# Swapping the operands of the conditioning products in a one-core hybrid encoder layer

**Profiler page.** One profiled execution on the slowest core, in us unless ns is written; L12 is line 12 of the kernel. 1 busy time (PEld: TensorE's weight loads), 2 busy tenths in 40 slices (PEclk: granted clock), 3 DMA queues, 4 the chain that ended last, 5 costly groups with the idle time before them and its releaser, 6 DMA issues.

```text
span 1941.6 us, 30282 instructions
## 1 busy us (share of the span) xinstructions
PE 1823.5 (94%) x11206; PEld 1728.7 (89%) x11206; DVE 979.6 (50%) x2263; ACT 584.8 (30%) x1115; POOL 473.9 (24%) x273
## 2 busy tenths in 40 slices
PE   7599999999989988889999969999999999999996
PEld 2498999999978887767999959999999999999996
DVE  1547888898155555555663344343434343434344
ACT  3345566631244444444320151010111111111112
POOL 0421222224211011111222232222222222222220
PEclk9699999999989898999999969999999999999998
DMA  7420124342342224654334101111111111111112
GB/s 276 127 60 23 56 91 117 94 126 88 114 105 59 68 50 91 171 144 134 101 114 154 34 22 44 44 43 43 43 43 43 43 43 43 43 43 43 43 43 92
DMA packets 179317, 153.40 MB, mean 79 GB/s; under 512 B 20240, under 2 KB 162016, under 8 KB 178688
## 3 DMA queue, kind: packets, MB, share of 16 engines
q1 hardware_dynamic: 175328, 137.31, 24.6%
q10 hardware_dynamic: 3920, 15.19, 1.9%
HBM read 127.34 MB, written 25.19 MB: 79 GB/s over the span
## 4 chain that ended last, share of the span: by engine, by line
PE 85%; DVE 6%; ACT 4%; issue 2%; DMA 2%; POOL 1%; SPq 0%; DVEq 0%; ACTq 0%; POOLq 0%
PE psum L791 65%; PE psum L1066 5%; PE psum L1084 3%; PE psum L1057 3%; PE psum L915 2%; PE psum L948 2%; PE psum L1029 1%; PE psum L1030 1%; PE psum L829 1%; DVE u_lo L1941 1%; DVE h_f L1558 1%; PE psum L1033 1%; DMA out<-y_out 1%; DVE score L1615 1%; DVE logit L1753 1%
## 5 line engine op out<-in xcount | busy, mean ns | idle before, releaser
L791 PE MATMUL psum<-h_hi,w_hi 128*128 128x362 f32 (+1 forms) x1440 | 477.9, 332 | 17.5 <-POOL h_lo L769 10.7
L791 PE MATMUL psum<-h_lo,w_hi 128*128 128x362 f32 (+1 forms) x1440 | 475.9, 330 | 0.0
L791 PE MATMUL psum<-h_hi,w_lo 128*128 128x362 f32 (+1 forms) x1440 | 475.0, 330 | 0.0
L724 POOL CAST w_hi<-w_raw 128x1024 fp32r<-128x1024 f32 x112 | 124.7, 1113 | 1024.5 <-PEq L795 828.8
L791 PEld LDWEIGHTS psum<-h_hi,w_hi 128*128 128x128 f32 x1440 | 273.0, 190 | 21.4 <-POOL h_lo L769 12.6
L726 POOL TENSOR_TENSOR w_lo<-w_raw,w_hi 128x1024 fp32r<-128x1024 f32 x112 | 275.7, 2462 | 9.0
L1891 DVE SCALAR_TENSOR_TENSOR xT<-psum,modT,xT 128x64 f32<-128x64 f32 (+7 forms) x288 | 136.3, 497 | 274.7 <-PE psum L791 274.7
L791 PEld LDWEIGHTS psum<-h_hi,w_lo 128*128 128x128 f32 x1440 | 273.5, 190 | 0.0
L791 PEld LDWEIGHTS psum<-h_lo,w_hi 128*128 128x128 f32 x1440 | 273.3, 190 | 0.0
L791 PE MATMUL psum<-u_hi,w_hi 128*128 128x362 f32 (+1 forms) x768 | 253.0, 329 | 2.7 <-DVE u_lo L1941 2.7
L791 PE MATMUL psum<-u_lo,w_hi 128*128 128x362 f32 (+1 forms) x768 | 252.1, 328 | 0.0
(11 more groups left out here) (286 smaller groups left out, 2834.9 us busy)
## 6 DMA issues: line engine op xcount, KB each, us to landing
w_raw<-in_w_in SPq DMA_DIRECT2D x32, 512.0 KB, 4.1
ada_c<-in_w_ada SPq DMA_DIRECT2D x32, 512.0 KB, 4.0
w_raw<-in_w_up SPq DMA_DIRECT2D x32, 512.0 KB, 4.0
w_raw<-in_w_down SPq DMA_DIRECT2D x32, 512.0 KB, 3.4
zT_scratch<-z_out ACTq DMA_DIRECT2D x27, 544.0 KB, 2.7
q_raw<-zT_scratch SPq DMA_DIRECT2D x32, 272.0 KB, 5.3
gate<-zT_scratch SPq DMA_DIRECT2D x16, 544.0 KB, 4.6
ada_w<-in_w_ada SPq DMA_DIRECT2D x4, 2048.0 KB, 9.5
```

The source lines that it names most:

```text
L724: pl.tensor_copy(w_hi[slot][:, :], w_raw[slot][:, :]).then_inc(sem("w_hi_made"), 1)
L791: ins = pe.matmul(bank(b, n), w[:, k, wc], x[:, a, c0:c0 + n], start=(m == 0 and p == 0), stop=(m == len(wk) - 1 and p == 2))
```

**Starting point.**

| what | value |
|---|---|
| time, median of 3 runs | 1946.13 us (1943.4 to 1952.39) |
| profiled execution: time, span | 1943.4 us, 1941.6 us |
| TensorE matmul busy | 1823.5 us (94%) |
| TensorE weight load busy | 1728.7 us (89%) |
| VectorE, ScalarE, GpSimd busy | 979.6, 584.8, 473.9 us |
| mean granted TensorE clock | 0.966 of full speed |
| TensorE in the chain that ended last | 85% of the span |

**Computes.**

```python
def trunk_layer(x, c, mixer, w_ada, b_ada, g_norm1, w_in, w_oa, w_ob, w_out, g_norm2, w_up, w_down):
    mod = jnp.einsum('bd,de->be', jax.nn.silu(c), w_ada) + b_ada        # 1024 -> 6 * 1024
    sh1, sc1, gt1, sh2, sc2, gt2 = jnp.split(mod[:, None, :], 6, axis=-1)
    h = rms_norm(x, g_norm1) * (1.0 + sc1) + sh1
    q_a, k_a, v_a, q_idx, k_idx, w_idx, q_b, k_b, v_b, gate_a, gate_b = project_in(h, w_in)
    y_a, y_b, state = mixer(q_a, k_a, v_a, q_idx, k_idx, w_idx, q_b, k_b, v_b)   # sparse, sliding window
    merged = (jax.nn.sigmoid(gate_a) * jnp.einsum('bte,ed->btd', y_a, w_oa)
              + jax.nn.sigmoid(gate_b) * jnp.einsum('bte,ed->btd', y_b, w_ob))
    x = x + gt1 * jnp.einsum('btd,de->bte', merged, w_out)
    h2 = rms_norm(x, g_norm2) * (1.0 + sc2) + sh2
    u = jax.nn.relu(jnp.einsum('btd,df->btf', h2, w_up))
    x = x + gt2 * jnp.einsum('btf,fd->btd', u * u, w_down)
    return x, state
```

**Change tried.** The chunk of `w_ada` becomes the stationary operand and the two vectors become the moving one, so that the results land as columns, at a place of its own for each chunk in two PSUM banks. The copies into `ada_rows`, its memset and the eight transposes go; VectorE adds `b_ada` straight from the two banks, in four strided instructions in place of two. The chunks have three buffers in place of two, the third where `ada_rows` was.

```diff
-        ada_c = [at(f"ada_c{s}", [P, KT, P], F32, B + (2304, 12992)[s]) for s in range(2)]
-        ada_rows = at("ada_rows", [P, 8, P], F32, B + 14016)
+        ada_c = [at(f"ada_c{s}", [P, KT, P], F32, B + (2304, 12992, 14016)[s]) for s in range(3)]
...
-        def ada_out_at(j):
-            return bank(6 + (NA + j) % 2, 512, slice(0, 2))[:, 2 * P:3 * P]
+        def ada_bank(j):
+            return bank(6 + (NA + j) % 2)
...
             def load_ada_chunk(j):
-                if j >= 2:
-                    sp.wait_ge(sem("ada_used"), 4 + j - 1)
-                sp.dma_start(ada_c[j % 2][:, :, :],
+                if j >= 3:
+                    sp.wait_ge(sem("ada_used"), 4 + j - 2)
+                sp.dma_start(ada_c[j % 3][:, :, :],
                              bass.AP(w_ada.tensor, 2 * DM + P * j, [[6 * DM, P], [P * 6 * DM, KT], [1, P]]))\
-                    .then_inc(sem(f"ada_c_in{j % 2}"), 16)
+                    .then_inc(sem(f"ada_c_in{j % 3}"), 16)
...
             def ada_chunk(j):
-                pe.wait_ge(sem(f"ada_c_in{j % 2}"), 16 * (j // 2 + 1))
+                pe.wait_ge(sem(f"ada_c_in{j % 3}"), 16 * (j // 3 + 1))
                 for k in range(KT):
-                    ins = pe.matmul(ada_out_at(j), siluT[:, k::KT], ada_c[j % 2][:, k, :],
+                    ins = pe.matmul(ada_bank(j)[:, 256 + 2 * j:258 + 2 * j], ada_c[j % 3][:, k, :], siluT[:, k::KT],
                                     start=(k == 0), stop=(k == KT - 1))
                 ins.then_inc(sem("ada_used"), 1)
...
-            for m in range(8):
-                ins = pe.transpose(bank(6, 1024)[:, m * P:m * P + P], ada_rows[:, m, :], ident[:, :])
-            ins.then_inc(sem("ada_turned"), 1)
...
-            def mod_out(c0, n, by_s):
+            def mod_out(c0, n, ps, step=1):
                 for s in range(2):
-                    link(dv.tensor_tensor(modT[:, c0:c0 + n, s], by_s[s], vecT[:, c0:c0 + n], ALU.add))
+                    ins = dv.tensor_tensor(modT[:, c0:c0 + n:step, s], ps.rearrange("p (m s) -> p m s", s=2)[:, ::step, s],
+                                           vecT[:, c0:c0 + n:step], ALU.add)
+                    link(ins)
...
-                j = n - NA
-                if 0 <= j < NADA:
-                    dv.tensor_copy(ada_rows[32 * (j % 4):32 * (j % 4) + 2, j // 4, :], ada_out_at(j))
...
-                    link(dv.memset(ada_rows[:, :, :], 0.0))
...
-            dv.wait_ge(sem("ada_turned"), 1)
-            mod_out(16, NADA, [bank(6, 1024)[:, s::32] for s in range(2)])
+            dv.wait_ge(sem("ada_used"), 4 + NADA)
+            for odd in range(2):
+                mod_out(16 + odd, NADA - odd, ada_bank(odd)[:, 256 + 2 * odd:256 + 2 * NADA], step=2)
             gain(gain2, 4, 56)
```

More of the change, by code:

```diff
@@ L1547, in _ @@
             dv.wait_ge(sem("mod_turned"), 1)
-            mod_out(0, 16, [bank(6, 32)[:, s::2] for s in range(2)])
+            mod_out(0, 16, bank(6, 32))
             gain(gain1, 1, 48)
```

**Predicted.** The prediction took TensorE to bound the attention stage, busy 126.48 of 140 us. From 1946 us it added 85 for the lower clock and took off 1 for the transposes: 2030 us, range 1943 to 2048.

**Outcome.** Change in run time: +3.4%.

The changed kernel takes 2015.07 us (median of 4 runs, 2011.38 to 2021.88); beside it the kernel before took 1949.26 us. The ratio is 1.034, 95% interval 1.029 to 1.039: slower, by about 66 us. The profiled execution took 2007.44 us, with a span of 2005.6 us (1941.6 before) and a mean granted clock of 0.922 (0.966 before).

A forecast was written before the change was run, and what follows sets the result against it.

The forecast's parts named there:

- The price of a product hardly moves.: Modulation products in window attention: 0.109 us each before, about 0.10 us at full clock after the operand swap.
- What remains is the clock: TensorE in window attention: products streaming few columns run at 0.50 (1.2 GHz), costing an estimated 80 to 90 us.
- The stage is entered at the lower level, most of it stays there: Window attention, entered at clock 0.50 (760 to 768 us), mostly stays there; all at half costs up to 113 us.
- Only the transposes were put down as a gain, 1 us.: Eight TensorE transposes (1.78 us) go, at most 1.4 us on the path; the 32 DVE copies hide.
- The third buffer has nothing to win.: Third chunk buffer in the attention stage: only 0.2 us of TensorE waiting to win.
- The other side: Work between attention chunks holds 2.4 GHz, only transposes are saved: about 1944 us; no change given 0.22, faster 0.08.

**Why the prediction was right, and where its terms were off.**

The prediction was a slowdown to 2030 us, range 1943 to 2048; 2015.07 us was measured. The main cause is the one it named. With 2 columns streamed for each product, TensorE's granted clock is at 0.50, 1.2 GHz, for most of window attention (mean 0.55, before 0.97), and all of TensorE's work there stretches. The run that shows it: the same kernel with 128 columns streamed for each product, and nothing else altered, takes 1940.75 us at a stage clock of 0.95, 74 us less.

- **"The price of a product hardly moves."** Right, and slightly pessimistic. A product is here one matmul instruction in the trace, two for each fp32 matmul. Counted from the chunk's start to the start of the value products behind it, a chunk of 16 took 1.84 us before (777.56 to 779.40), 1.70 us in the changed kernel while its clock was at 1.00 (775.31 to 777.01), and 1.79 us with 128 columns loaded and streamed. A product went from 0.115 to 0.106 us. The Trainium skill, "TensorE: Matmul & The Clock Gate", section "LDWEIGHTS (loading the stationary operand)", puts a load, in ns, at its columns divided by 1.2; for 128 columns that gives an estimate of 107 ns. The 0.106 us traced at a clock of 1.00 agrees; at 0.50 the trace differs, with 0.204 us a product (16 from 780.04 to 783.31 us).
- **"What remains is the clock": work that streams few columns runs at 0.50.** This came out right, but the two places it was read from could not show it. They were 4 us of uninterrupted work at 0.50 around the value products of branch a (664 to 668 us), and one-column products at 0.50 from 1112 us. Both lie behind idle time of TensorE: the second behind 3.89 us, the first behind a gap of 1.58 us, and value products of the same form ran at 1.00 ahead of that gap. From the kernel before (start, us, instruction, count, idle before):

```profile
653.78 1.52 PE L1066 MATMUL psum<-kv_tok,probT 128*128 128x64 f32 x12
...
657.77 0.55 PE L1057 MATMUL psum<-ident,logit 128*128 128x128 f32 x3 [1.58 <-DVE yA_lo L1788]
...
665.17 3.62 PE L1066 MATMUL psum<-kv_tok,probT 128*128 128x64 f32 x16
```

  The products at 653.78 us took 0.113 us each (12 up to 655.14 us, clock 1.00), those at 665.17 us 0.221 us (16 up to 668.71 us, clock 0.50). Idle time could have explained both places, and to that extent the forecast was lucky. What shows the step is the changed kernel: its clock rose at about 766 us and fell at 779.9 us with no gap longer than 0.74 us between, and with 128 columns streamed it stayed at 1.00 behind the same gap.
- **"The stage is entered at the lower level, most of it stays there": 80 to 90 us.** The direction was right, the size a little too large. The clock cost 74 us, by the difference of 2 to 128 columns streamed, and perhaps 3 us more, as each of the 32 chunks is 0.09 us longer with 128 columns. The step that was off is the entry: the clock was at 0.50 from 760 to 766 us but rose before the first chunk, and the stage ran its first 12 us at 1.00 (767 to 779 us). Later it came back three times for a few microseconds, between 800 and 890 us; what brought it back is not shown. At the lower clock the 17th unit took 6.29 us (chunk starts at 862.77 and 869.06), with 128 columns streamed 3.33 us (838.57 and 841.90): a factor of 1.9 for the same work, as estimated. Before the change it took 3.57 us (842.41 and 845.98), so the stretch against that kernel was 1.8. Part of the stretch filled idle time: TensorE's listed waits around this stage fell from 20.2 to 9.9 us, and the 8.4 us in which it had waited for GpSimd's query splits are gone. A unit with such a wait took 6.78 us before (786.16 to 792.94) and 6.76 us at the lower clock (786.62 to 793.38).
- **Only the transposes were put down as a gain, 1 us.** Too small. With the clock held up by wide streams the rest of the change is worth 7.5 us (1940.75 against 1948.27, ratio 0.9955). Two pieces of that were missed, both visible when the trace of that run is laid beside the one before. The memset of `ada_rows` (0.91 us) stood on VectorE ahead of the first biases of the stage, and without it the first chunk starts 1.4 us earlier. And a unit is about 0.23 us shorter: at the same place chunk starts are 4.91 us apart before (777.56 to 782.47) and 4.68 us with 128 columns loaded and streamed (775.37 to 780.05), of which 0.05 us lies in the chunk and the rest around it. Between the first and the last chunk start this gave 4.2 us (137.1 before, 132.9 then). The two pieces make 5.6 us; where the rest of the 7.5 us lies is not shown. How the gain divides among copies, operand order and the third buffer was not measured part by part.
- **The third buffer has nothing to win.** Consistent, not resolved: with it undone the slow kernel took 2017.14 us in place of 2015.07, inside the spread of either.
- **The other side: 1944 us, if the logits, transposes and value products between the chunks held 2.4 GHz.** The condition did not come true by itself; where it was forced, the time was 1940.75 us.

The gain of 7.5 us is there, then, but the clock takes 74 us from the stage, and what is left is the 66 us measured.

**What to carry to other kernels.**

Before swapping the operands of a matmul so that the small side is streamed, look at the granted clock, not only at the price of one product: the 512 instructions of the chunks (256 matmuls) were slightly cheaper at 2.4 GHz, and yet the stage lost 74 us. Search the trace of the kernel before for stretches in which TensorE is busy and the clock is 0.50; what it does there hints at whether the new products may bring the same. Look also at what came ahead: both such stretches read here lay behind idle time, so they were a warning and no proof. The test that decided kept the loads and widened the streams. Where the swap is wanted for its layout, streaming the few columns repeatedly can be nearly free: here 128 in place of 2 columns added 0.09 us to a chunk (1.70 to 1.79 us), and the stage's clock was 0.95.

**What was not expected of the hardware.**

With the same loads of 128 columns, most of the change between 2 and 128 streamed columns came above 32: 2015.07 us with 2, 2009.99 us with 32 (about 1990 us was expected), 1940.75 us with 128, at mean clocks of 0.922, 0.926 and 0.965. And a busy TensorE did not keep the higher clock: with 2 columns streamed it was busy 207 of 212 us at a mean of 0.55.
